# Two meetings joined by GpSimd without a drain, and the loads around a layer's last meeting moved, in a two-layer attention, retention and mixture-of-experts kernel

## The chip, the cores and the metric

The kernel runs on one core of a Trainium2 chip. The metric is device time in microseconds. The kernel before took 2461.91 us, the median of 3 runs (2460.16 to 2466.33).

## The reference, cut to what matters

```python
for l in range(DEPTH):                       # DEPTH = 2
    x, ctx = _layer(x, ctx, ...)             # x: 512 latent tokens, ctx: 256 context tokens, D = 1024
# in a layer:
h  = _modulate(x, norm_mix_w, sh_a, sc_a)    # rmsnorm(x) * w * (1 + scale) + shift
hc = _modulate(ctx, norm_mix_w, sh_ac, sc_ac)
... = project(h), project(hc)                # h @ w_in, then attention, retention, w_out
tokens = concat(_modulate(x, norm_ffn_w, sh_f, sc_f), the same of ctx)
y = _moe(tokens, ...)                        # router picks 2 of 32 experts for each token;
                                             # (silu(xb @ w_gate[e]) * (xb @ w_up[e])) @ w_down[e], by blocks of 128 rows
x = x + g_f * y[:512]; ctx = ctx + g_fc * y[512:]
```

All tensors are fp32. In `_modulate` the scale row and the norm weight enter as one factor, `w * (1 + scale)`. The rows `sh`, `sc` and `g` are there twice, one set for latent and one for context tokens. The last layer computes no context tokens behind its attention.

## The kernel before, in words

**Stages.** The kernel is written engine by engine, each with its own instruction stream and semaphores written by hand. A layer `l` has four stages: projection of the normed rows by `w_in`; neighbourhood attention; retention, output projection, router and routing tables; and the experts. Tokens stand in tiles of 128 rows in `X`: `NT` = 6 tiles (4 latent, `LAT`, and 2 context) in layer 0, 4 in layer 1's experts.

**Meetings.** At the end of each stage all five engines pass `meet`: an engine issues a drain, which waits for its own work and then adds 1 to `met`, and waits until `met` has 5 for each meeting so far. There are eight meetings. The third of a layer stands between routing and experts, the fourth between the experts and the next layer. After the fourth of layer 0, SyncE clears all semaphores of a stage (`sem_clear`, line 707) and adds to `cleared`, for which the four others wait (lines 894, 1262, 1575, 2128).

**Around the third meeting.** GpSimd gathers the rows of the first two blocks from `h_d` into `xg[0]` and `xg[1]` by indirect DMA (`gather`, lines 844 to 847), then meets. TensorE waits for the meeting, for `route_ready` and for `xg_in0`, then transposes block 0 (line 1204). SyncE loads the second expert's `w_down` behind the meeting (line 663).

**The experts.** A loop over 32 blocks, two in a turn. ScalarE makes `w_hi` (line 1548), VectorE and GpSimd make `w_lo` (lines 2082 and 885), TensorE multiplies (line 1223). The tiles `w_hi[3]` and `w_lo[3]` lie in `bc[2]` and `bc[3]`; `bc[0]` and `bc[1]` are free in this stage. Each block's rows leave by an indirect DMA to `y_d` (`store`, lines 859 to 862), the last one behind the loop. `y_out` counts the landed stores, by 16.

**Around the fourth meeting.** SyncE waits for the last store but one, loads the gates `ffn_gate` (`gb_in`), in layer 0 waits until the last matmul has used its weights, and loads four rows of the next layer's modulation into `bc[0]` to `bc[3]`, each broadcast to 128 partitions: scale and shift for latents, then for context (line 515, `load_mod`). GpSimd waits for the last store, then meets. Behind the meeting SyncE loads `normw` (line 708), and for each tile `t` the two expert rows `y1[t]` and `y2[t]` (line 711), with three pieces of `w_in` between them.

**The combination, which is the front of the next layer.** For each tile ScalarE scales `y1[t]` (line 1581), VectorE adds the second expert and multiplies by the gate (lines 2136 and 2137, then `z_gated`), GpSimd adds to `X` (line 740), ScalarE sums squares (line 1305), VectorE makes the mean (line 1743), GpSimd the power (line 745), VectorE scales the row by `bc[0]` or `bc[2]` (line 1751), GpSimd adds the shift (line 733), TensorE transposes (line 934), ScalarE and VectorE split into high and low (lines 1276 and 1759), and TensorE projects (line 978). `scale_norm_weight` (line 1739) makes `bc[0]` and `bc[2]` from scale row and `normw`, before, both at once and ahead of tile 0. In VectorE's stream the mean of tile `t - 1`, a low part of `w_in` (line 1765) and the row of tile `t - 1` stand behind line 2137 of tile `t`. In layer 1 VectorE adds to `X` itself (line 2143) and SyncE stores the output (line 719).

Of the kernel before, what the change touches and what calls it, by code (L numbers as in the profile page):

```python
# [23 lines left out]
P = 128  # L24
DEPTH, D, SEQ, CTX = 2, 1024, 512, 256
ROWS, COLS = 8, 64
KD = D // P
LAT = SEQ // P
NT = (SEQ + CTX) // P
TOK = SEQ + CTX  # L30
# [9 lines left out]
UNITS = 12  # L40
POOL_LOWS = [7, 9]
DVE_LOWS = [u for u in range(UNITS) if u not in POOL_LOWS]
N_W = 4
# [35 lines left out]
def build(nc, A):  # L79
    stack = ExitStack()  # L80
    with stack:
# [3 lines left out]
        def sem(name):  # L85
            return stack.enter_context(nc.semaphore(name))

        def dram(name, shape, dt=F32):
            return nc.dram_tensor(name, shape, dt).ap()
# [9 lines left out]
        bc = [bcs[:, i * D:(i + 1) * D] for i in range(4)]  # L99
# [47 lines left out]
        def area(off, shape):  # L147
            n = int(np.prod(shape))
            names = "abc"[:len(shape)]
            v = arena[:, off:off + n]  # L150
            if len(shape) > 1:
                pat = f"p ({' '.join(names)}) -> p {' '.join(names)}"
                v = v.rearrange(pat, **{names[i]: shape[i] for i in range(len(shape))})
            return v
# [24 lines left out]
        normw = area(QB, (D,))  # L179
# [78 lines left out]
        y1 = [area(y_at[2 * i], (D,)) for i in range(NT)]  # L258
        y2 = [area(y_at[2 * i + 1], (D,)) for i in range(NT)]
# [38 lines left out]
        y_d = dram("y_d", (2 * TOK, D))  # L298
# [7 lines left out]
        passed = sem("passed")  # L306
# [31 lines left out]
        met = sem("met")  # L338
        cleared = sem("cleared")

        def S(l, name):
            return SEMS[l if name in KEPT else None, name]

        steps = {"dve": 0, "act": 0, "pool": 0}
        meetings = {}
# [9 lines left out]
        def meet(eng, who):  # L355

            meetings[who] = meetings.get(who, 0) + 1
            eng.drain().then_inc(met, 1)  # L358
            eng.wait_ge(met, 5 * meetings[who])

        def tiles(l):

            return NT if l < DEPTH - 1 else LAT
# [126 lines left out]
        def _(sp):  # L490
# [21 lines left out]
            def load_mod(l, dst, i, q):  # L512

                src = mod_d[l][q // 2].rearrange("(j s) x -> s j x", s=32)[i, 2 * (q % 2):2 * (q % 2) + 2, :]
                return sp.dma_start(dst.rearrange("p (a b) -> p a b", a=2), src.partition_broadcast(P))

            def load_w(l, w):

                sp.dma_start(wc[w % 3], A["w_in"][l, w]).then_inc(S(l, f"wc_in{w % 3}"), 16)
# [40 lines left out]
            for l in range(DEPTH):  # L560
# [121 lines left out]
                n_pairs = sp.value_load(ints[0:1, 79:80], min_val=NE // 2, max_val=NBLK // 2 - 1)  # L682
# [14 lines left out]
                    load_mod(l, ffn_gate[i], i, 5).then_inc(S(l, "gb_in"), 16)  # L697
                if l < DEPTH - 1:

                    sp.sem_inc(passed, 1)  # L700
                    sp.wait_ge(S(l, "w_used"), 2 * n_pairs * UNITS + N_W)
                    for n, (i, q) in enumerate(((0, 1), (0, 0), (1, 1), (1, 0))):
                        load_mod(l + 1, bc[n][:, :], i, q).then_inc(S(l, "next_in"), 16)
                meet(sp, "sp")
                if l < DEPTH - 1:
                    numbers = [s_.num for (k_, _), s_ in SEMS.items() if k_ is None]
                    sp.sem_clear(range(min(numbers), max(numbers) + 1)).then_inc(cleared, 1)
                    sp.dma_start(normw, A["norm_mix_w"][l + 1].partition_broadcast(P)).then_inc(S(l, "next_in"), 16)
                for t in range(tiles(l)):
                    for k, buf in ((0, y1), (1, y2)):  # L710
                        sp.dma_start(buf[t], y_d[k * TOK + t * P:k * TOK + (t + 1) * P, :])\
                            .then_inc(S(l, f"y_in{t}"), 16)
                    if l < DEPTH - 1 and 1 <= t <= 3:

                        load_w(l + 1, t - 1)
                if l == DEPTH - 1:
                    for t in range(LAT):
                        sp.wait_ge(S(l, "comb_done"), t + 1)
# [5 lines left out]
        def _(pool):  # L724
# [4 lines left out]
            for l in range(DEPTH):  # L729
# [18 lines left out]
                n = 0  # L748
# [102 lines left out]
                pool.wait_ge(S(l, "token_ready"), 1)  # L851
                gather(0, slice(0, 1), 1)
                gather(1, slice(1, 2), 1)
                meet(pool, "pool")
                n_pairs = pool.value_load(ints[0:1, 79:80], min_val=NE // 2, max_val=NBLK // 2 - 1)

                def store(column, s, count):
# [31 lines left out]
                for s in range(2):  # L889
                    pool.wait_ge(S(l, f"xg_in{s}"), 16 * n_pairs + 16)  # L890
                pool.sem_inc(passed, 1)
                meet(pool, "pool")
                if l < DEPTH - 1:
                    pool.wait_ge(cleared, 1)
                    pool.drain()
# [371 lines left out]
        def _(act_e):  # L1267
# [40 lines left out]
            for l in range(DEPTH):  # L1308
# [23 lines left out]
                for s in range(len(slots) + 2):  # L1332
                    if s in at:
                        n = at[s]
# [163 lines left out]
                for n in range(nt + 2):  # L1498
                    if n >= 2:
                        t = n - 2  # L1500
# [37 lines left out]
                n_pairs = act_e.value_load(ints[0:1, 79:80], min_val=NE // 2, max_val=NBLK // 2 - 1)  # L1538
# [38 lines left out]

                for t in range(nt + 1):
                    if t < nt:
                        act_e.wait_ge(S(l, f"y_in{t}"), 32)  # L1580
                        act_e.activation(y1[t], y1[t], ACT.Copy, scale=wgt[:, 2 * t:2 * t + 1])\
                            .then_inc(S(l, "z_first"), 1)
                    if l < DEPTH - 1:
                        if t >= 1:
                            act_e.wait_ge(S(l, "comb_done"), t)
                        front(l + 1, t)
# [3 lines left out]
        def _(dve):  # L1590
# [144 lines left out]
            def scale_norm_weight(streams):  # L1735

                for i in streams:
                    n = 2 * i
                    link(dve.scalar_tensor_tensor(bc[n][:, :], bc[n][:, :], 1.0, normw, ALU.add, ALU.mult))
# [28 lines left out]
            def front(l, t):  # L1768

                if l and t >= 1:  # L1770

                    mean_square(l, t - 1)
                if l and t in (2, 3, 4):
                    low_wc(l, t - 2)
                if t >= 1:
                    mixer_row(l, t - 1)
                if l == 0:
                    mean_square(l, t)
                    if t in (2, 3, 4):
                        low_wc(l, t - 2)  # L1780
                if t in ((2, 3) if l == 0 else (2, 3, 4)):
                    low_h(l, t - 2)
# [8 lines left out]
            for l in range(DEPTH):  # L1791
# [268 lines left out]
                for n in range(2 * nt):  # L2060
                    c, t = divmod(n, nt)
# [16 lines left out]
                n_pairs = dve.value_load(ints[0:1, 79:80], min_val=NE // 2, max_val=NBLK // 2 - 1)  # L2078
# [48 lines left out]
                if l < DEPTH - 1:  # L2127
                    dve.wait_ge(cleared, 1)
                    dve.drain()
                    dve.wait_ge(S(l, "next_in"), 80)  # L2130
                    scale_norm_weight((0, 1))
                dve.wait_ge(S(l, "gb_in"), 32)
                for t in range(nt):
                    v = y1[t]
                    dve.wait_ge(S(l, "z_first"), t + 1)
                    link(dve.scalar_tensor_tensor(v, y2[t], wgt[:, 2 * t + 1:2 * t + 2], v, ALU.mult, ALU.add))
                    dve.tensor_tensor(v, v, ffn_gate[0 if t < LAT else 1], ALU.mult).then_inc(S(l, "z_gated"), 1)
                    if l < DEPTH - 1:

                        front(l + 1, t)  # L2140
                    else:
                        dve.wait_ge(S(l, "z_gated"), t + 1)
                        dve.tensor_tensor(X[:, t, :], X[:, t, :], v, ALU.add).then_inc(S(l, "comb_done"), 1)
# [80 lines left out]
```

## Time and profile before

| | |
|---|---|
| median of 3 runs | 2461.91 us (2460.16 to 2466.33) |
| the profiled execution, its own time | 2461.66 us |
| its span | 2459.8 us |
| TensorE busy (matmul) | 2185.3 us, 89% |
| VectorE, ScalarE, GpSimd busy | 1562.8, 1350.4, 819.3 us |
| mean granted TensorE clock | 0.94 of full speed |

How to read it: the span is the time between the first and the last record; the program's own time is 1.86 us longer. An engine's share is an average over all stages. The chain that ended last is followed back from the last instruction, at each step to what released it. "POOLq", "SPq" and "ACTq" are the queues of GpSimd, SyncE and ScalarE, in which drains, semaphore operations and DMA issues stand. POOL is GpSimd, DVE VectorE, ACT ScalarE, PE TensorE and PEld its weight load.

### The profile page before, as it was taken

The numbers are of one execution on the slowest core, as the hardware profiler recorded it, in microseconds if no ns is written. First come the engines' busy times: TensorE is split into PE (matmuls) and PEld (weight loads), VectorE is DVE, ScalarE is ACT, GpSimd is POOL, SyncE is SP. The second block draws the span as 40 slices with busy tenths as digits, with TensorE's granted clock in tenths as the row PEclk, the third lists the DMA queues.
The fourth block names the chain that finished last, engine by engine and source line by source line (L and its number), as shares of the span: only waits on it lengthen the run. The fifth ranks groups of instructions, "written<-read, shape, count | busy, mean of one in ns | idle before, by whom it ended". The sixth has DMA issues, their size and how long they took to land.

```text
span 2459.8 us, 37702 instructions
## 1 busy us (share of the span) xinstructions
PE 2185.3 (89%) x12824; PEld 1804.7 (73%) x12824; DVE 1562.8 (64%) x2276; ACT 1350.4 (55%) x1947; POOL 819.3 (33%) x636
## 2 busy tenths in 40 slices
PE   3899998889499999999962999998859999999994
PEld 1888997764378888888852889977448888888883
DVE  2433324543578888888858424255358888888885
ACT  1221224651178888888853222255128888888883
POOL 2210003450044444544525100044114445445451
PEclk6999999999689999999986999999959999999997
DMA  7265343121489999999933452432269999999983
GB/s 292 103 210 193 121 126 99 54 64 40 200 314 369 370 366 359 365 361 371 367 123 142 159 204 93 149 106 74 73 235 341 354 362 362 355 360 357 355 340 126
DMA packets 120522, 579.10 MB, mean 235 GB/s; under 512 B 23664, under 2 KB 25456, under 8 KB 97904
## 3 DMA queue, kind: packets, MB, share of 16 engines
q1 hardware_dynamic: 100848, 556.82, 61.0%
q0 software_dynamic: 19584, 21.03, 2.5%
q8 instruction: 62, 1.02, 0.2%
q14 instruction: 28, 0.23, 0.0%
HBM read 575.67 MB, written 50.86 MB: 255 GB/s over the span
## 4 chain that ended last, share of the span: by engine, by line
PE 81%; DVE 8%; POOL 3%; DMA 2%; ACT 2%; issue 2%; POOLq 1%; SPq 0%; ACTq 0%; DVEq 0%
PE PS L1223 43%; PE PS L978 20%; PE PS L1131 4%; PE PS L1250 2%; PE PS L914 2%; PE PS L1204 1%; PE PS L1007 1%; PE PS L1022 1%; PE PS L1041 1%; DVE arena L2112 1%; DVE arena L1751 1%; PE PS L1157 1%; DMA arena<-in_ada_w 1%; POOLq L358 1%; PE PS L954 1%
## 5 line engine op out<-in xcount | busy, mean ns | idle before, releaser
L1548 ACT ACTIVATE w_hi<-arena 128x1024 fp32r<-128x1024 f32 x768 | 800.5, 1062 | 109.4 <-PE PS L1223 102.6
L2082 DVE TENSOR_TENSOR w_lo<-arena,w_hi 128x1024 fp32r<-128x1024 f32 x640 | 800.2, 1307 | 26.3 <-ACT w_hi L1548 20.5
L978 PE MATMUL PS<-wc_hi,h_hi 128*128 128x256 f32 x1408 | 411.8, 292 | 27.7 <-DVE h_lo L1759 22.6
L978 PE MATMUL PS<-wc_hi,h_lo 128*128 128x256 f32 x1408 | 403.1, 286 | 0.0
L978 PE MATMUL PS<-wc_lo,h_hi 128*128 128x256 f32 x1408 | 403.1, 286 | 0.0
L885 POOL TENSOR_TENSOR w_lo<-arena,w_hi 128x1024 fp32r<-128x1024 f32 x128 | 347.0, 2711 | 116.0 <-ACT w_hi L1548 116.0
L1223 PE MATMUL PS<-w_hi,x_hi 128*128 128x512 f32 x1024 | 318.1, 392 | 4.3 <-ACT w_hi L1548 4.3
L978 PEld LDWEIGHTS PS<-wc_hi,h_hi 128*128 128x128 f32 x1408 | 274.9, 195 | 62.6 <-issue 62.6
L1223 PE MATMUL PS<-w_lo,x_hi 128*128 128x512 f32 x1024 | 317.6, 391 | 0.0
L1223 PE MATMUL PS<-w_hi,x_lo 128*128 128x512 f32 x1024 | 317.0, 391 | 0.0
L978 PEld LDWEIGHTS PS<-wc_hi,h_lo 128*128 128x128 f32 x1408 | 275.5, 196 | 0.0
L978 PEld LDWEIGHTS PS<-wc_lo,h_hi 128*128 128x128 f32 x1408 | 274.9, 195 | 0.0
L1223 PEld LDWEIGHTS PS<-w_hi,x_hi 128*128 128x128 f32 x1024 | 193.6, 189 | 45.3 <-ACT w_hi L1548 5.1
L1223 PEld LDWEIGHTS PS<-w_hi,x_lo 128*128 128x128 f32 x1024 | 193.6, 189 | 40.6
L1223 PEld LDWEIGHTS PS<-w_lo,x_hi 128*128 128x128 f32 x1024 | 193.3, 189 | 40.4
L1765 DVE TENSOR_TENSOR wc_lo<-arena,wc_hi 128x1024 fp32r<-128x1024 f32 x64 | 79.3, 1240 | 219.3 <-ACT wc_hi L1283 219.3
L859 POOL COPY tabs<-tabs 128x1 int32 (+1 forms) x68 | 48.8, 718 | 376.1 <-ACT arena L1533 365.3
L1223 PE MATMUL PS<-w_hi,a_hi 128*128 128x512 f32 x512 | 165.3, 404 | 0.0
L1223 PE MATMUL PS<-w_lo,a_hi 128*128 128x512 f32 x512 | 158.8, 391 | 0.0
L1223 PE MATMUL PS<-w_hi,a_lo 128*128 128x512 f32 x512 | 158.4, 391 | 0.0
L1283 ACT ACTIVATE wc_hi<-arena 128x1024 fp32r<-128x1024 f32 x64 | 67.4, 1055 | 108.8 <-DMA arena<-in_w_in 108.8
L1223 PEld LDWEIGHTS PS<-w_lo,a_hi 128*128 128x128 f32 x512 | 96.0, 188 | 21.3 <-DVE w_lo L2082 0.2
(214 smaller groups left out, 3005.5 us busy)
## 6 DMA issues: line engine op xcount, KB each, us to landing
arena<-in_exp_w_gate SPq DMA_DIRECT2D x64, 2048.0 KB, 10.3
arena<-in_exp_w_up SPq DMA_DIRECT2D x64, 2048.0 KB, 9.9
arena<-in_exp_w_down SPq DMA_DIRECT2D x64, 2048.0 KB, 8.8
arena<-in_w_in SPq DMA_DIRECT2D x64, 512.0 KB, 3.8
arena<-in_ada_w SPq DMA_DIRECT2D x20, 1024.0 KB, 4.9
bc<-in_ada_w SPq DMA_DIRECT2D x20, 1024.0 KB, 4.8
arena<-y_d SPq DMA_DIRECT2D x20, 512.0 KB, 8.8
arena<-in_ada_w SPq DMA_DIRECT2D x4, 2048.0 KB, 14.3
```

The lines of the kernel that those rows point to most:

```text
L358: eng.drain().then_inc(met, 1)
L859: pool.tensor_copy(y_idx[s], y_place[:, column]).then_inc(S(l, "y_idx_cp"), 1)
L885: pool.tensor_tensor(w_lo[u % N_W][:, :, :], raw(s, u), w_hi[u % N_W][:, :, :].bitcast(F32), ALU.subtract).then_inc(S(l, "wlo_pool"), 1)
L914: mm = pe.matmul(PS[7][32 * j:32 * j + 32, :], sc32[:, k, :], w[:, j, :], start=(k == 0), stop=(k == KD - 1), skip_group_check=True)
L978: mm = pe.matmul(bank[:, tile * HC:(tile + 1) * HC], x[:, kk, t * P:(t + 1) * P], y[w % 3][:, k, :], start=(kk == 0 and i == 0 and tile == 0),
L1131: mm = pe.matmul(PS[OUT_BANKS[(c * nt + t) % N_OUT]][:, :], (mixT_na, mixT)[k // 4][:, k % 4, t * P:(t + 1) * P], (wo0, wo1)[c][:, k, :], ...
L1223: mm = pe.matmul(banks[k][:, :], x[k], w[u % N_W][:, k, :], start=start and i == 0 and (k == 0 or not one), stop=stop and i == 2 and (k == ...
L1250: mm = pe.transpose(PS[4 + 3 * half][:, f % 2 * P:(f % 2 + 1) * P], act[:, f * P:(f + 1) * P], ident[:, :])
L1283: act_e.activation(wc_hi[w % 3][:, :, :], wc[w % 3], ACT.Copy).then_inc(S(l, "wch_ready"), 1)
L1548: act_e.activation(w_hi[u % N_W][:, :, :], raw(s, u), ACT.Copy).then_inc(S(l, "whi_ready"), 1)
L1765: dve.tensor_tensor(wc_lo[w % 3][:, :, :], wc[w % 3], wc_hi[w % 3][:, :, :].bitcast(F32), ALU.subtract)\
L2082: dve.tensor_tensor(dst, src, hi.bitcast(F32), ALU.subtract).then_inc(S(l, ready), 1)
```

## The change

GpSimd passes the third and the fourth meeting of each layer with `meet_landed`, an increment of `met` by its queue and the wait, with no drain. SyncE waits itself for the last store (`y_out`), loads the expert rows of tile 0, in layer 0 the norm weight, and the expert rows of tile 1, and then meets. Of the four modulation rows those of the latents (`bc[0]`, `bc[1]`) are loaded without the wait for `w_used`, right behind the gates; those of context tokens (`bc[2]`, `bc[3]`) behind the expert rows of tile 3, and they count on `y_in4`, so ScalarE's and VectorE's waits for it go from 32 to 64. The three pieces of `w_in` are issued ahead of tiles 2, 3 and 4. VectorE makes `bc[0]` behind the gate of tile 0 and `bc[2]` behind the gate of tile 4.

```diff
--- before.py
+++ after.py
@@ -358,6 +358,12 @@
             eng.drain().then_inc(met, 1)
             eng.wait_ge(met, 5 * meetings[who])
 
+        def meet_landed(pool):
+
+            meetings["pool"] = meetings.get("pool", 0) + 1
+            pool.sem_inc(met, 1)
+            pool.wait_ge(met, 5 * meetings["pool"])
+
         def tiles(l):
 
             return NT if l < DEPTH - 1 else LAT
@@ -697,22 +703,32 @@
                     load_mod(l, ffn_gate[i], i, 5).then_inc(S(l, "gb_in"), 16)
                 if l < DEPTH - 1:
 
-                    sp.sem_inc(passed, 1)
-                    sp.wait_ge(S(l, "w_used"), 2 * n_pairs * UNITS + N_W)
-                    for n, (i, q) in enumerate(((0, 1), (0, 0), (1, 1), (1, 0))):
-                        load_mod(l + 1, bc[n][:, :], i, q).then_inc(S(l, "next_in"), 16)
+                    for n, q in enumerate((1, 0)):
+                        load_mod(l + 1, bc[n][:, :], 0, q).then_inc(S(l, "next_in"), 16)
+
+                sp.sem_inc(passed, 1)
+                sp.wait_ge(S(l, "y_out"), 32 * n_pairs + 32)
+
+                def load_y(t):
+                    for k, buf in ((0, y1), (1, y2)):
+                        sp.dma_start(buf[t], y_d[k * TOK + t * P:k * TOK + (t + 1) * P, :])\
+                            .then_inc(S(l, f"y_in{t}"), 16)
+
+                load_y(0)
+                if l < DEPTH - 1:
+                    sp.dma_start(normw, A["norm_mix_w"][l + 1].partition_broadcast(P)).then_inc(S(l, "next_in"), 16)
+                load_y(1)
                 meet(sp, "sp")
                 if l < DEPTH - 1:
                     numbers = [s_.num for (k_, _), s_ in SEMS.items() if k_ is None]
                     sp.sem_clear(range(min(numbers), max(numbers) + 1)).then_inc(cleared, 1)
-                    sp.dma_start(normw, A["norm_mix_w"][l + 1].partition_broadcast(P)).then_inc(S(l, "next_in"), 16)
-                for t in range(tiles(l)):
-                    for k, buf in ((0, y1), (1, y2)):
-                        sp.dma_start(buf[t], y_d[k * TOK + t * P:k * TOK + (t + 1) * P, :])\
-                            .then_inc(S(l, f"y_in{t}"), 16)
-                    if l < DEPTH - 1 and 1 <= t <= 3:
-
-                        load_w(l + 1, t - 1)
+                for t in range(2, tiles(l)):
+                    if l < DEPTH - 1 and t < 5:
+                        load_w(l + 1, t - 2)
+                    if l < DEPTH - 1 and t == LAT:
+                        for n, q in enumerate((1, 0)):
+                            load_mod(l + 1, bc[2 + n][:, :], 1, q).then_inc(S(l, f"y_in{LAT}"), 16)
+                    load_y(t)
                 if l == DEPTH - 1:
                     for t in range(LAT):
                         sp.wait_ge(S(l, "comb_done"), t + 1)
@@ -851,7 +867,7 @@
                 pool.wait_ge(S(l, "token_ready"), 1)
                 gather(0, slice(0, 1), 1)
                 gather(1, slice(1, 2), 1)
-                meet(pool, "pool")
+                meet_landed(pool)
                 n_pairs = pool.value_load(ints[0:1, 79:80], min_val=NE // 2, max_val=NBLK // 2 - 1)
 
                 def store(column, s, count):
@@ -889,7 +905,7 @@
                 for s in range(2):
                     pool.wait_ge(S(l, f"xg_in{s}"), 16 * n_pairs + 16)
                 pool.sem_inc(passed, 1)
-                meet(pool, "pool")
+                meet_landed(pool)
                 if l < DEPTH - 1:
                     pool.wait_ge(cleared, 1)
                     pool.drain()
@@ -1577,7 +1593,7 @@
 
                 for t in range(nt + 1):
                     if t < nt:
-                        act_e.wait_ge(S(l, f"y_in{t}"), 32)
+                        act_e.wait_ge(S(l, f"y_in{t}"), 64 if l < DEPTH - 1 and t == LAT else 32)
                         act_e.activation(y1[t], y1[t], ACT.Copy, scale=wgt[:, 2 * t:2 * t + 1])\
                             .then_inc(S(l, "z_first"), 1)
                     if l < DEPTH - 1:
@@ -2127,8 +2143,6 @@
                 if l < DEPTH - 1:
                     dve.wait_ge(cleared, 1)
                     dve.drain()
-                    dve.wait_ge(S(l, "next_in"), 80)
-                    scale_norm_weight((0, 1))
                 dve.wait_ge(S(l, "gb_in"), 32)
                 for t in range(nt):
                     v = y1[t]
@@ -2137,6 +2151,12 @@
                     dve.tensor_tensor(v, v, ffn_gate[0 if t < LAT else 1], ALU.mult).then_inc(S(l, "z_gated"), 1)
                     if l < DEPTH - 1:
 
+                        if t == 0:
+                            dve.wait_ge(S(l, "next_in"), 48)
+                            scale_norm_weight((0,))
+                        if t == LAT:
+                            dve.wait_ge(S(l, f"y_in{LAT}"), 64)
+                            scale_norm_weight((1,))
                         front(l + 1, t)
                     else:
                         dve.wait_ge(S(l, "z_gated"), t + 1)
```

## Rows read from the trace of the kernel before

**Rows 1.** The page: shares of the chain that ended last, by line.

```profile
PE PS L1223 43%; PE PS L978 20%; PE PS L1131 4%; PE PS L1250 2%; PE PS L914 2%; PE PS L1204 1%; PE PS L1007 1%; PE PS L1022 1%; PE PS L1041 1%; DVE arena L2112 1%; DVE arena L1751 1%; PE PS L1157 1%; DMA arena<-in_ada_w 1%; POOLq L358 1%; PE PS L954 1%
```

**Rows 2.** The chain in order of time, third meetings: start us, us, what.

```profile
672.48 1.27 POOL arena L847
...
674.62 4.59 POOLq L358
...
679.25 1.99 PE PS L1204 x8
...
1827.30 1.15 POOL arena L847
...
1829.32 3.62 POOLq L358
...
1832.98 1.99 PE PS L1204 x8
```

**Rows 3.** The chain around layer 0's fourth meeting.

```profile
1273.12 8.70 DMA y_d<-arena,tabs
...
1282.04 5.46 POOLq L358
...
1288.67 6.29 DMA arena<-y_d
...
1294.99 1.16 ACT arena L1581
```

**Rows 4.** The chain around layer 1's fourth meeting.

```profile
2426.73 3.21 DMA y_d<-arena,tabs
...
2430.17 5.47 POOLq L358
...
2435.65 0.33 SPq L711
...
2436.03 4.46 DMA arena<-y_d
```

**Rows 5.** Queue instructions by line: count, duration ns min/median/max.

```profile
L891 POOLq EVENT_SEMAPHORE  x1: 43/43/43, 1281.9 to 1281.9; - x1
...
L895 POOLq DRAIN  x1: 46/46/46, 1287.8 to 1287.8; - x1
```

**Rows 6.** Line 847 (gather): first gather of layer 0, of layer 1, then the loop's 31.

```profile
DMA to landing us min/median/max: 4.4/4.4/4.4
...
DMA to landing us min/median/max: 3.4/3.4/3.4
...
DMA to landing us min/median/max: 2.2/6.0/7.7
```

**Rows 7.** DMA issues, last mod load and last expert row: KB each, us to landing.

```profile
bc<-mod_d SPq DMA_DIRECT2D x1, 512.0 KB, 9.0
...
arena<-y_d SPq DMA_DIRECT2D x1, 512.0 KB, 15.9
```

**Rows 8.** Timeline, 1270 to 1304 us: start, us, engine, line, op [idle before <-releaser].

```profile
1270.72 1.90 SPq L515 DMA_DIRECT2D bc<-mod_d  x4
...
1292.19 2.48 DVE L1739 SCALAR_TENSOR_TENSOR bc<-bc,arena 128x1024 f32<-128x1024 f32 x2 [23.10 <-DMA arena<-in_norm_mix_w]
...
1298.91 3.30 POOL L740 TENSOR_TENSOR X<-X,arena 128x1024 f32<-128x1024 f32 x1 [24.79 <-DVE arena L2137]
...
1300.05 3.25 DVE L2137 TENSOR_TENSOR arena<-arena 128x1024 f32<-128x1024 f32 x1
...
1303.42 0.15 DVE L1743 TENSOR_SCALAR small<-small 128x1 f32<-128x1 f32 x1
```

**Rows 9.** Timeline around tile 4, 1330 to 1333 us.

```profile
1330.43 1.22 DVE L2137 TENSOR_TENSOR arena<-arena 128x1024 f32<-128x1024 f32 x1
...
1331.58 0.14 DVE L1743 TENSOR_SCALAR small<-small 128x1 f32<-128x1 f32 x1
...
1331.80 1.46 POOL L745 TENSOR_TENSOR small<-small 128x1 f32<-128x1 f32 x1 [2.48 <-DVE small L1743]
```

## The prediction

> **What bounds the kernel now.** I read the page first, for the shares of the chain that ended last. TensorE's expert matmuls of line 1223 hold 43% of it and the projection of line 978 20%; GpSimd's drains, the queue's line 358, hold about 1% [rows 1]. 1% of 2460 is 25 us, and that is all that this part of the change can touch directly. Inside the expert loop and the projection nothing is edited, so I then read only the chain in order of time around the meetings, to see what each releases and what is late next.
>
> At both third meetings the chain runs from GpSimd's gathers through its drain to TensorE's first transposes [rows 2]. The drain takes 4.59 and 3.62 us and TensorE starts 0.04 us behind it.
>
> At the fourth meeting of layer 0 the chain is: the last store lands after 8.70 us, at 1281.82; the drain runs from 1282.04 to 1287.50; SyncE clears and issues; the two expert rows of tile 0 are there at 1294.96; ScalarE starts at 1294.99 [rows 3]. At layer 1's the same steps are a store of 3.21 us, to 2429.94, a drain of 5.47, and rows that land 4.46 us behind the second issue, at 2440.49 [rows 4]. In both the drain begins when the store has landed already, so its 5.46 us wait for nothing that the chain shows. Behind that stands a stage with VectorE and GpSimd on the chain in layer 0, and the end of the program in layer 1.
>
> **Third meetings.** Without the drain GpSimd's increment goes out at about 674.6, where the drain was issued; an increment in the same queue, just ahead of layer 0's fourth drain, took 43 ns [rows 5]. TensorE then waits for its other condition, the first gather. It was issued at 672.48 and landed 4.4 us later, at 676.9; in layer 1 1827.30 + 3.4 = 1830.7 [rows 2, 6]. TensorE started at 679.25 and 1832.98, so the gains are 2.4 and 2.3 us, 4.7 in all, and not the 8.2 of the two drains. The second gather is first wanted a block later.
>
> What moves with it: SyncE's 2 MB load of the second expert's down weights, behind the same meeting, is now issued at about 674.7, 2.2 us ahead of the first gather's landing in layer 0, and at 1829.4 in layer 1, 1.3 us ahead of it. By the time that it moves bytes the gather has a microsecond or so left. In the loop, where weight loads run all the time, a gather takes 6.0 us in the median and 7.7 at most [rows 6]. If both took 7.7, TensorE would start at 680.2 and 1835.0, 3.0 us in all later than before. Both gathers have most of their time behind them when the load starts, so I take 0.3 us off: gain 4.4, bounds -3.0 and 4.7. The Trainium skill ("DMA: Bandwidth & Descriptors", section Queues, rings and completion order) says that an engine takes turns between its queues packet by packet; by that rule the load would take every second turn from the gather, which doubles what is left of it: with 1 us left the gain of layer 0 would be 1.4 instead of 2.1. What stands behind on GpSimd is the first store with its index copy; it starts earlier by as much or more. Behind TensorE come ScalarE's high parts and the first matmul, all in the same order as before.
>
> **Fourth meeting of layer 0.** Five terms, in the order of the chain.
>
> First, the store. It takes 8.70 us here and 3.21 in layer 1 [rows 3, 4]. The difference is what runs beside it: in layer 0 SyncE issues four modulation rows of 512 KB from 1270.72 on, and the last of them needs 9.0 us, so it lands at about 1281.1, 0.7 us ahead of the store [rows 7, 8]. After the change two of them have gone 10 us earlier, behind the gates, and two come later; nothing runs beside the store. I take the price of layer 1: landed at 1273.12 + 3.2 = 1276.3, 5.5 us earlier. Bounds: 3.2 and 8.7 us.
>
> Second, the drain, 5.46 us, and SyncE's clear and `normw` ahead of the rows. SyncE issues the rows of tile 0 itself when the store has landed: first issue at 1276.4, second 0.48 later [rows 8] at 1276.9.
>
> Third, the rows' own time: 6.29 us behind the second issue in layer 0, with 512 KB of `normw` queued ahead, 4.46 in layer 1 with nothing ahead [rows 3, 4]. Now nothing is ahead: I take 4.46, landing at 1281.3; the upper bound is 6.29. Against 1294.96 that is 13.6 us.
>
> Fourth, whether anything else holds ScalarE then. Between store and meeting SyncE issues five loads of 0.48, 2.4 us, to 1278.8, and then drains and clears. Clear and two issues filled the step from 1287.50 to 1288.67 before [rows 3], so the clear is 0.2 to 0.3 us, and `cleared` is there at about 1279.3, 2 us ahead of the rows. GpSimd's second drain, behind `cleared`, took 0.05 us [rows 5], but it stood behind the slow one. If the 5.46 moves to it, GpSimd is ready at 1279.3 + 5.5 = 1284.8; it is wanted when the gate of tile 0 is done, which was 1298.9 - 1295.0 = 3.9 us behind ScalarE's start, so at 1285.2. Hidden by 0.4 us; cost nothing, at most 0.5 if the rows land earlier.
>
> Fifth, what was hidden before and is not now. `scale_norm_weight` ran while VectorE waited for the rows: 2.48 us for two, from 1292.19 to 1294.67 [rows 8]. Now each, of 1.24, stands in VectorE's stream ahead of the mean of the tile before. That mean is on the chain: at tile 1 VectorE's line 2137 ended at 1303.30 and the mean ran at 1303.42, with GpSimd idle until it came; at tile 4 line 2137 ended at 1331.65 and the mean ran at 1331.58, and GpSimd had waited 2.48 us for it [rows 8, 9]. I add both in full, 2.5 us. VectorE's line 2137 took 3.25 us beside GpSimd's line 740, against 1.22 alone [rows 8, 9]: the two take turns, so GpSimd's add cannot run under the scale either. If instead they were hidden the cost would be nothing.
>
> What the moved loads delay: the rows of tile 1 now land behind `normw` too, 1.3 to 1.8 us further from tile 0's, but VectorE takes tile 1 only behind the first scale and GpSimd's add. The `w_in` pieces come ahead of tile 2 and earlier in absolute time. The context tiles' modulation rows are asked for at tile 4, 36.7 us behind ScalarE's start, and even the slowest row load took 15.9 us [rows 7]. All hidden.
>
> Sum: 13.6 - 2.5 = 11.1. The worst of the bounds together, 5.5 less for the store and 1.8 less for the rows, is 3.8; the best, with the scales free, is 13.6.
>
> **Fourth meeting of layer 1.** No modulation rows, no scale. SyncE's first issue moves from 2435.65 to the landing of the store, 2430.0: 5.6 us. ScalarE waits for the meeting too: SyncE reaches it four issues later, at about 2432.1, and the rows land at 2434.9, so that is hidden. Behind it VectorE works through four tiles as before. Bounds 5.0 (the meeting late, below) and 5.7.
>
> **Sum.** 4.4 + 11.1 + 5.6 = 21.1 us. The profiled execution took 2461.66 us, 0.25 under the median, so 2440.6.
>
> **Rivals.** (a) The store stays slow: 8.7 us for a reason other than the modulation rows. For it: its data is layer 0's and not layer 1's. Against it: it lands 0.7 us behind them. Time 2440.6 + 5.5 = 2446.1. (b) GpSimd pays at the increment what it paid in the drain: the 5.46 us are time in which its queue cannot answer. Against it: the increment of 43 ns right ahead of the drain [rows 5]. Then the third meetings gain nothing, -4.4. SyncE's own wait still brings the rows early, and only the meeting is late: 1276.5 + 5.5, then the clear, 1282.5 against rows at 1281.3, -1.2; in layer 1 2430.0 + 5.5 = 2435.5 against 2434.9, -0.6. Time 2440.6 + 4.4 + 1.2 + 0.6 = 2446.8. (c) The gathers lose to the early weight load and the rows to the loads behind them: -2 to -5, about 2444. (d) On the other side: the context tiles' modulation rows, now queued behind 6 MB, come late at tile 4, where VectorE waits for 64 on `y_in4` and the rest of the stage waits for VectorE. It asks at about 1281.3 + 36.7 + 1.2 = 1319, and they are issued at about 1283 (1279.3 and seven issues). To bring the kernel to no gain they must land 21 us later, at 1340, and to slow it by 0.3%, which is 7.4 us and about what a measurement of this kernel can tell from no change, at 1348, 65 us behind their issue, four times the slowest row load. Time 2470 if it were so.
>
> **How the numbers follow.** My forecast 0.60, (a) 0.12, (b) 0.09, (c) 0.10, (d) 0.02; 0.07 is left for causes that no row shows, such as a TensorE clock that climbs later behind a shorter pause, of which I give 0.05 to no change and 0.02 to slower. So faster 0.91, same 0.05, slower 0.04. The range goes from all the best bounds, 4.7 + 13.6 + 5.7 = 24.0, or 2437.7, rounded down to 2437 to (b) with a little of (c), 2449; that leaves out under 2 in 10.
>
> **What would show it.** No drain of GpSimd at the third and fourth meetings. First transposes of line 1204 4.4 us behind the first gather's start, 3.4 in layer 1. The last store of layer 0 at 3 to 4 us. ScalarE's line 1581 8.3 us behind that store's start instead of 21.9, and last in layer 1 at 8.2 instead of 13.8. VectorE's first scale between lines 2137 and 2136, and line 978's first matmul on tile 4 about 2.5 us later behind line 1581's start than before. Wrong if the store stays at 8.7, if line 895 takes 5 us and GpSimd's line 740 waits for it, if a gather takes 6 us or more, or if ScalarE's last wait is for `cleared`.

## Result, and the profile after

| | before | after |
|---|---|---|
| median, runs taken with the result | 2461.03 us (2458.06 to 2466.33, 4 runs) | 2436.62 us (2434.7 to 2439.15, 4 runs) |
| span of the profiled execution | 2459.8 us | 2433.6 us |

The ratio of the times is 0.9899, 95% interval 0.9879 to 0.9919. The kernel is 24.4 us faster; 21.1 were forecast, and the time lies 0.4 us under the range that the prediction gave, 2437 to 2449. Lines have other numbers now: 515 is 521, 711 is 714, 895 is 911, 733 is 749, 740 is 756, 745 is 761, 978 is 994, 1204 is 1220, 1581 is 1597, 1739 is 1755, 1743 is 1759, 1751 is 1767, 1765 is 1781, 2136 and 2137 are 2150 and 2151.

The chain of the changed kernel around both third meetings, in order of time (start us, us, what), against [rows 2]:

```profile
668.97 4.54 DMA arena<-h_d,idx_slot
673.51 0.14 issue
673.64 1.96 PE PS L1220 x8
...
1809.52 3.32 DMA arena<-h_d,idx_slot
1812.84 0.14 issue
1812.97 1.96 PE PS L1220 x8
```

Where the drain stood there is the gather's own transfer. From the gather's issue to TensorE's transposes it is 4.67 and 3.45 us, where it was 6.77 and 5.68: 2.1 and 2.2 us gained. SyncE's 2 MB load of `w_down` is issued at 671.15, and the second gather, issued at 671.3 and so beside it, takes 7.7 us to land where it took 4.2; in layer 1 it is 7.6 us and was 3.3. TensorE wants that gather only with the second block, at 690.65, so this costs nothing here.

The same view around layer 0's fourth meeting, against [rows 3], and around layer 1's, against [rows 4]:

```profile
1266.44 3.17 DMA y_d<-arena,tabs
1269.62 0.34 SPq L714
...
1271.43 7.79 DMA arena<-y_d
1279.23 0.02 issue
1279.25 1.16 ACT arena L1597
...
1335.41 5.34 PE PS L994 x24
...
2406.01 3.22 DMA y_d<-arena,tabs
2409.23 0.02 issue
2409.24 0.34 SPq L714
2409.58 0.04 issue
2409.62 4.59 DMA arena<-y_d
...
2414.30 1.16 ACT arena L1597
```

The store of layer 0 takes 3.17 us and no longer 8.70, SyncE issues 0.01 us behind its landing, and there is no drain. The row of 7.79 us is not tile 0's but the second row load of tile 1, and the ScalarE row behind it is tile 1's. In layer 1 ScalarE starts 8.29 us behind the store's issue instead of 13.84 [rows 4].

The timeline of the changed kernel behind the store, against [rows 8, 9]:

```profile
1274.55 1.15 ACT L1597 ACTIVATE arena<-arena,small 128x1024 f32<-128x1024 f32 x1 [9.34 <-DMA arena<-y_d]
...
1277.13 1.23 DVE L2151 TENSOR_TENSOR arena<-arena 128x1024 f32<-128x1024 f32 x1
...
1278.27 1.22 DVE L1755 SCALAR_TENSOR_TENSOR bc<-bc,arena 128x1024 f32<-128x1024 f32 x1
1278.46 3.23 POOL L756 TENSOR_TENSOR X<-X,arena 128x1024 f32<-128x1024 f32 x1 [11.02 <-DVE arena L2151]
1279.25 1.15 ACT L1597 ACTIVATE arena<-arena,small 128x1024 f32<-128x1024 f32 x1 [3.56 <-DMA arena<-y_d]
1280.51 2.26 DVE L2150 SCALAR_TENSOR_TENSOR arena<-arena,small 128x1024 f32<-128x1024 f32 x1 [1.02 <-ACT arena L1597]
...
1312.10 1.22 DVE L1755 SCALAR_TENSOR_TENSOR bc<-bc,arena 128x1024 f32<-128x1024 f32 x1
1313.35 0.15 DVE L1759 TENSOR_SCALAR small<-small 128x1 f32<-128x1 f32 x1
...
1313.59 1.46 POOL L761 TENSOR_TENSOR small<-small 128x1 f32<-128x1 f32 x1 [3.75 <-DVE small L1759]
```

ScalarE takes tile 0 8.11 us behind the store's issue, where it was 21.87 [rows 3]. VectorE's first scale (1755) runs ahead of tile 1, GpSimd's add (756) waits for it, and VectorE's tile 1 (2150) waits for GpSimd: 2.26 us instead of 1.28. The second scale stands ahead of tile 3's mean, for which GpSimd now waited 3.75 us, where it was 2.48 [rows 9].

GpSimd's second drain, by line (count, duration ns), against [rows 5]:

```profile
L911 POOLq DRAIN  x1: 5617/5617/5617, 1272.7 to 1272.7; - x1
```

It took 46 ns before and takes 5.6 us now: the long drain has moved there. It ends at 1278.3; GpSimd's add was wanted at 1278.36, the end of line 2151, and started at 1278.46, 0.1 us behind it, as before (0.08). So it is hidden, and by some 0.1 us only.

**The two spans by stages.** All times in us, each from the start of one row to the start of the next.

| stretch | before | after | gain |
|---|---|---|---|
| start to layer 0's first gather (nothing edited) | 672.48 | 668.97 | 3.5 |
| first gather to transposes, layer 0 | 6.77 | 4.67 | 2.1 |
| transposes to the last store | 593.87 | 592.80 | 1.1 |
| last store to the first matmul on tile 4 | 80.49 | 68.97 | 11.5 |
| that matmul to layer 1's first gather | 473.69 | 474.11 | -0.4 |
| first gather to transposes, layer 1 | 5.68 | 3.45 | 2.2 |
| transposes to the last store | 593.75 | 593.04 | 0.7 |
| last store to ScalarE's first scaling | 13.84 | 8.29 | 5.6 |
| to the end of the span | 19.23 | 19.30 | -0.1 |

The stretch to the first matmul on tile 4 covers all six tiles, as TensorE takes tiles 4 and 5 together. The four edited places give 21.4 us. The other 4.8 of the spans' difference lie in stretches without an edited line, most of them ahead of the first gather. Whether that is the change's doing was the open question.

### The profile page after: what moved, and what is told of

The parts are those of the page before. It is cut to its first block, busy times and chain, and to the rows that moved or that the text cites. A ratio compares the mean times of both kernels' runs of the same rounds, so it can differ in the third digit from the quotient of the medians.

```text
span 2433.6 us, 37706 instructions
## 1 busy us (share of the span) xinstructions
PE 2183.6 (90%) x12824; PEld 1805.0 (74%) x12824; DVE 1561.6 (64%) x2276; ACT 1351.4 (56%) x1947; POOL 820.0 (34%) x636
## 4 chain that ended last, share of the span: by engine, by line
PE 81%; DVE 9%; DMA 3%; ACT 3%; POOL 2%; issue 2%; SPq 0%; ACTq 0%; POOLq 0%; DVEq 0%
PE PS L1239 44%; PE PS L994 21%; PE PS L1147 4%; PE PS L1266 2%; PE PS L930 2%; PE PS L1220 1%; PE PS L1023 1%; PE PS L1038 1%; PE PS L1057 1%; DVE arena L2128 1%; DVE arena L1767 1%; PE PS L1173 1%; DMA arena<-in_ada_w 1%; PE PS L970 1%; ACT arena L1489 1%
## 5 line engine op out<-in xcount | busy, mean ns | idle before, releaser
L1239 PEld LDWEIGHTS PS<-w_hi,a_lo 128*128 128x128 f32 x512 | 96.1, 188 | 21.2
```

The costliest lines, as they stand in the source:

```text
L1239: mm = pe.matmul(banks[k][:, :], x[k], w[u % N_W][:, k, :], start=start and i == 0 and (k == 0 or not one), stop=stop and i == 2 and (k == ...
```

## Experiments

In all of them "stage" is the stretch from layer 0's last store to the first matmul on tile 4, 80.5 us before and 69.0 after. The kernel before was run again beside each set: 2458.63 us (17 runs), 2458.60 (11) and 2460.02 (11) in the medians of the three sets.

**1. The changed kernel again, twice.** No edit. In the first set:

> The changed kernel again, beside five more runs of the kernel before. In the two traces at hand the edited places give 21.4 us: third meetings 2.1 and 2.2 (from the first gather's issue to TensorE's transposes 6.77 and 5.68 before, 4.67 and 3.45 after), layer 0's fourth 11.5 (from the last store's issue to the first matmul on tile 4: 80.5 before, 69.0 after), layer 1's fourth 5.6 (from the last store's issue to ScalarE's first scaling: 13.8 before, 8.3 after); but the medians are 24.4 us apart. Theory S: the 3 us left are scatter of stages that the change doesn't touch (3.5 us lie ahead of the first gather, where no line is edited), so over more runs the difference comes down to 20 to 22.5 us, ratio 0.9910 to 0.9918. Theory E: the change saves 3 us more somewhere outside the four places, so the ratio stays at 0.9895 to 0.9903 and the same stage is short again in the new trace: again some 3 us or more ahead of the first gather.

In the third set:

> The changed kernel a third time, now beside the two versions that move GpSimd's work, so that the three are compared in one set of runs. Its four places gave 21.4 and 21.4 us in two traces. If scatter of untouched stages was all that made the first comparison 24.4 us, this one lies at 20 to 22.5 us again.

Measured 2438.04 us (5 runs; ratio 0.992, 0.9907 to 0.9933) and 2437.57 (6 runs; 0.9916, 0.9899 to 0.9933): 20.6 and 22.4 us faster. The four places gave 2.2, 11.5, 2.2 and 5.6 us, 21.5, in the one trace and 2.3, 11.6, 2.1 and 5.7, 21.7, in the other. The stretch ahead of the first gather was 672.09 and 670.98 us. Over all the traces of this study it lies between 667.89 and 674.23, though no kernel edits anything in it, and the stretch from tile 4's first matmul to layer 1's gather between 473.1 and 476.3. The second theory, a saving outside the places, falls: the short stretch did not come back. What makes these stretches differ from execution to execution by 3 to 6 us stays open. TensorE's granted clock is at most a part of it: what it lacked of full speed up to 660 us, added up in pieces of 10 us, is 41 us in the shortest case (667.89) and 48.5 in the longest (674.23), but 43.7 and 43.6 in the changed kernel's two executions of 668.97 and 672.09.

**2. The drains alone.** Two lines:

```diff
-                meet(pool, "pool")
+                meet_landed(pool)
...
-                meet(pool, "pool")
+                meet_landed(pool)
```

> GpSimd joins the third and fourth meetings without a drain, nothing else. If the drains are worth what they last at the fourth meetings and what is left behind the gather's landing at the third: 2.1 + 2.2 + 5.5 + 5.5 = 15.3 us, about 2445.7 against 2461, the last store of layer 0 stays at 8 to 9 us. If GpSimd pays at its next instruction (the drain of line 895, behind the clear, takes 5 us and GpSimd's first add waits for it), layer 0's fourth meeting gives less than 5.5, down to 2. If the increment waits as the drain did, the gain is nothing.

Measured 2446.84 us (6 runs; ratio 0.9949, 0.9936 to 0.9961), 11.8 us faster. In the places the trace has 2.2 and 2.1 at the third meetings, 4.9 in layer 0's stage (75.58) and 5.4 in layer 1, 14.6 in all. That is 0.7 under the 15.3 expected, 0.4 of it by a store that took 9.06 us. The median shows 2.8 less than the places; the profiled execution, which took the median's time, has the longest stretch ahead of the first gather of all. The chain at layer 0's fourth meeting:

```profile
1272.60 9.06 DMA y_d<-arena,tabs
...
1281.81 0.06 issue
1281.87 0.03 POOLq L364
1281.91 0.22 SPq L713
...
1283.07 6.43 DMA arena<-y_d
```

GpSimd's increment and wait are one row of 0.03 us where 5.46 stood. Line 364 is `meet_landed`, 713 the clear. Here too the drain behind the clear took 5.6 us, by line:

```profile
L901 POOLq DRAIN  x1: 5617/5617/5617, 1282.2 to 1282.2; - x1
```

It was over at 1287.8, and GpSimd's add was wanted at 1293.4.

**3. The loads ahead of the meeting alone.** SyncE's part as in the change, but all four modulation rows ahead as before, and GpSimd's drains kept:

```diff
+                sp.wait_ge(S(l, "y_out"), 32 * n_pairs + 32)
+                load_y(0)
+                if l < DEPTH - 1:
+                    sp.dma_start(normw, A["norm_mix_w"][l + 1].partition_broadcast(P)).then_inc(S(l, "next_in"), 16)
+                load_y(1)
                 meet(sp, "sp")
...
-                for t in range(tiles(l)):
+                for t in range(2, tiles(l)):
```

> SyncE waits for the last store itself and loads the rows of tiles 0 and 1 and the norm weight ahead of the meeting; GpSimd drains as before, the modulation rows and both scales are as before. The rows then land while GpSimd drains, and the meeting is last: layer 1's ScalarE starts 9.0 us behind the store's issue (3.2 + 0.2 + 5.5 + 0.1) instead of 13.8, a gain of 4.8; in layer 0 VectorE starts both scales at the clear and takes tile 0 some 2.5 us later, a gain of about 5.9. Sum 10.7, time about 2450. Together with the drains alone (15.3) and the modulation rows alone (3) that is 29, and the whole change gave 21.4 in its places: loads and drains overlap by some 8 us. The rival, that the early loads are worth nothing while the drain stands, gives 2461.

Measured 2448.69 us (5 runs; ratio 0.9965, 0.9952 to 0.9978), 9.9 us faster. Layer 1 gave 4.9, as expected (4.8). The stage of layer 0 is 76.61 us, 3.9 less and not 5.9. Its timeline (1589 is ScalarE's scaling, 1747 the scales, 2144 the first line of VectorE's tile 0):

```profile
1269.78 1.00 POOL L870 DMA_INDIRECT y_d<-arena,tabs  x1 [0.88 <-POOL tabs L867]
1279.08 0.81 SPq L709 DMA_DIRECT2D arena<-y_d  x2
1279.94 0.42 SPq L714 DMA_DIRECT2D arena<-in_norm_mix_w  x1
...
1285.13 1.15 ACT L1589 ACTIVATE arena<-arena,small 128x1024 f32<-128x1024 f32 x1 [16.58 <-SPq L719]
...
1286.53 2.48 DVE L1747 SCALAR_TENSOR_TENSOR bc<-bc,arena 128x1024 f32<-128x1024 f32 x2 [20.76 <-DMA arena<-in_norm_mix_w]
...
1289.05 1.28 DVE L2144 SCALAR_TENSOR_TENSOR arena<-arena,small 128x1024 f32<-128x1024 f32 x1
```

ScalarE waited for the clear (16.58 us, put down to SyncE) with the rows landed. But VectorE, which here does both scales ahead of tile 0, waited for the norm weight, queued behind the rows: 6.6 us from issue to 1286.5, 1.4 us later than ScalarE's start. The store took 9.3 us, 0.6 more than before. These two are the 2 us that are missing.

**4. The modulation rows alone.** In two parts, with the scales behind the gates of tiles 0 and 4; meetings and row loads as before:

```diff
-                    sp.sem_inc(passed, 1)
-                    sp.wait_ge(S(l, "w_used"), 2 * n_pairs * UNITS + N_W)
-                    for n, (i, q) in enumerate(((0, 1), (0, 0), (1, 1), (1, 0))):
-                        load_mod(l + 1, bc[n][:, :], i, q).then_inc(S(l, "next_in"), 16)
+                    for n, q in enumerate((1, 0)):
+                        load_mod(l + 1, bc[n][:, :], 0, q).then_inc(S(l, "next_in"), 16)
...
```

> The modulation rows in two parts and the two scales behind the gates of tiles 0 and 4, nothing else. As forecast: the last store of layer 0 falls from 8.7 to 3.2 us, -5.5, and the scales cost 1.24 each, +2.5: 3.0 us faster, 2458, from the last store's issue to the first matmul on tile 4 77.5 us. If the store was slow for its own data it stays at 8.7, and the kernel is 2.5 us slower, 2463.5. If the scales are hidden, 5.5 faster.

Measured 2455.52 us (11 runs; ratio 0.9988, 0.9979 to 0.9997), 3.1 us faster. Its chain:

```profile
1270.00 3.17 DMA y_d<-arena,tabs
...
1273.39 5.46 POOLq L358
...
1280.02 6.04 DMA arena<-y_d
1286.09 1.16 ACT arena L1582
...
1289.89 1.15 DVE bc L1740
```

The store fell to 3.17 us with this edit alone, and the scale (1740) stands on the chain. The stage is 76.96 us, 3.5 less.

**5. Half the modulation rows beside the store.** The changed kernel, with those of context tokens back behind the last matmul:

```diff
+                    sp.sem_inc(passed, 1)
+                    sp.wait_ge(S(l, "w_used"), 2 * n_pairs * UNITS + N_W)
+                    for n, q in enumerate((1, 0)):
+                        load_mod(l + 1, bc[2 + n][:, :], 1, q).then_inc(S(l, f"y_in{LAT}"), 16)
...
```

> The changed kernel, but with the modulation rows of context tokens issued where they were before, behind the last matmul's use of its weights and so beside the last store of layer 0; only the latents' two have gone ahead. Alone, the two parts measured store landings of 3.2 us (rows in two parts) and 9.1 and 9.3 us (four rows beside it). If the store is slow by what is queued beside it, half the bytes give 5 to 6.5 us, 2 to 3 us slower than the changed kernel (2440.5 to 2441.5 if it takes 2438). If only the fourth row or some threshold made it slow, 3.2 us and no change.

Measured 2440.52 us (6 runs), 2.5 to 3.9 us above the changed kernel's three medians, and in the chain:

```profile
1266.46 5.37 DMA y_d<-arena,tabs
```

Nothing beside the store 3.2 us, 1 MB 5.4, 2 MB 8.7 to 9.3: the store is slow by what is queued beside it. The stage was 71.24 us, 2.3 longer, all of it the store.

**6. No scales.** The changed kernel without the two calls; layer 1's first norm leaves out the factor w (1 + scale) down to the plain scale row.

```diff
-                            scale_norm_weight((0,))
...
-                            scale_norm_weight((1,))
```

> The changed kernel without both scale_norm_weight calls at the layer boundary: layer 1's first norm leaves out w and 1 +. The wait for norm weight goes with them at tile 0; all loads stay. The prediction charged 2.5 us for the two. If VectorE's turn is the whole price, from the last store's issue to the first matmul on tile 4 it is 69.0 - 2.5 = 66.5 us. The rival is that tile 0's is hidden: in the changed kernel's trace the second rows of tile 1 land 4.7 us behind those of tile 0 and ScalarE waits 3.56 us for them, so VectorE is idle there; but GpSimd's add of tile 0 waited for the scale, 1.1 us, and pushed VectorE's tile 1 behind it. By that only 1.1 to 1.2 come back at tile 0 and 1.2 at tile 4, 66.6 to 66.7; with tile 0's wholly hidden 67.8.

The stage was 66.83 us, 2.0 to 2.2 less (2433.62 us, 4 runs; that is 3.0 to 4.4 us under the changed kernel's medians, which are of other sets; the stage explains 2.0 to 2.2 of it). In its timeline:

```profile
1279.49 2.34 POOL L756 TENSOR_TENSOR X<-X,arena 128x1024 f32<-128x1024 f32 x1 [11.03 <-DVE arena L2151]
1280.29 1.15 ACT L1597 ACTIVATE arena<-arena,small 128x1024 f32<-128x1024 f32 x1 [3.54 <-DMA arena<-y_d]
1281.55 1.36 DVE L2150 SCALAR_TENSOR_TENSOR arena<-arena,small 128x1024 f32<-128x1024 f32 x1 [2.15 <-ACT arena L1597]
```

Without the scale GpSimd's add takes 2.34 us and not 3.23, and VectorE's tile 1 1.36 and not 2.26. So tile 0's scale cost 0.9 us, through GpSimd, though VectorE had waited for tile 1's rows anyway; tile 4's the full 1.2. That lies between "2.5" and "tile 0's hidden".

**7. GpSimd's adds on VectorE.** Two versions of the changed kernel. In the first VectorE adds to `X` at the boundary, in the second it adds the shift as well (the lines from `if t >= 1` on):

```diff
-                        pool.wait_ge(S(l - 1, "z_gated"), t + 1)
-                        pool.tensor_tensor(X[:, t, :], X[:, t, :], y1[t], ALU.add)\
-                            .then_inc(S(l - 1, "comb_done"), 1)
...
+                    dve.wait_ge(S(l, "z_gated"), t + 1)
+                    dve.tensor_tensor(X[:, t, :], X[:, t, :], v, ALU.add).then_inc(S(l, "comb_done"), 1)
...
-                    if t >= 1:
+                    if t >= 1 and l == 0:
                         shift_row(t - 1)
...
+                if l:
+                    dve.wait_ge(S(l, "hrow_scaled"), t + 1)
+                    dve.tensor_tensor(hrow1[t % 2], hrow1[t % 2], bc[1 if t < LAT else 3][:, :], ALU.add)\
+                        .then_inc(S(l, "hrow_ready"), 1)
```

> The changed kernel with the add to X at the layer boundary on VectorE, as in the last layer, and not on GpSimd. Reason: through this stage VectorE's operations on two SBUF tensors and GpSimd's take turns (3.25 and 3.37 us beside GpSimd against 1.22 to 1.29 alone), so the stage lasts as long as the two together, and the add is 2.33 us on GpSimd, 1.22 on VectorE. If the turns are what bounds it, each of six tiles is 0.9 to 1.1 us shorter: from the last store's issue to the first matmul on tile 4 63 us instead of 69.0, time about 2432.5. If VectorE by itself is the bound, each tile is 1.2 longer: 75 us, 2445.

> The same with the shift (hrow + row of bc) on VectorE too, so that GpSimd has only the power left in this stage. The shift is 2.34 us on GpSimd, of which 1.2 lie beside VectorE's low parts from PSUM, and 1.22 on VectorE. By turns alone the two are nearly equal: within 0.3 us a tile of the run before, 61.5 to 65 us from store to tile 4, 2431 to 2434. If VectorE had slack that GpSimd's shift used, this one is up to 7 us slower than the run before.

And in the third set:

> The add to X on VectorE, again. Its stage was 4.9 us shorter than the changed kernel's (64.1 against 69.0 from the last store to tile 4); the medians said 6.6. Expected 4.5 to 6 us under the changed kernel.

> Add and shift on VectorE, again. In its trace the stage was 62.3 us, 1.8 under the version with the add alone, but its median was 2.3 us higher. If the trace is right, 1.8 us faster than the add alone, 6.7 under the changed kernel; if the median is, something behind the stage takes it back, and the stretch from tile 4's first matmul to layer 1's first gather is longer than 473 to 474.5 us.

The changed kernel's figures are of the first and third set, the others' of the second and third.

| | stage, two traces | medians, two sets | ratio to before |
|---|---|---|---|
| changed kernel | 69.02, 68.86 | 2438.04, 2437.57 | 0.992, 0.9916 |
| add on VectorE | 64.14, 64.32 | 2431.45, 2433.03 | 0.9885 (0.9868 to 0.9901), 0.9897 (0.9879 to 0.9915) |
| add and shift on VectorE | 62.31, 62.75 | 2433.77, 2431.73 | 0.9897 (0.9882 to 0.9912), 0.9887 (0.9867 to 0.9907) |

The add on VectorE is worth 4.5 to 4.9 us, 0.8 a tile, a little under the 0.9 to 1.1 expected. The shift gives another 1.6 to 1.8 in both traces; the medians of the two versions stand once the one way and once the other, so between them only the traces decide. The stretch behind the stage was 474.0 and 473.9 us with both on VectorE, so nothing there takes the gain back. Of the theories the turns hold: VectorE got six more operations of 1.2 us and the stage became shorter. Timeline of the first, third set, one tile (1762 scales the row, 749 adds the shift, 2145 adds the second expert's row):

```profile
1293.35 1.28 DVE L1762 SCALAR_TENSOR_TENSOR arena<-X,small,bc 128x1024 f32<-128x1024 f32 x1 [0.45 <-POOL small L756]
...
1294.71 2.35 POOL L749 TENSOR_TENSOR arena<-arena,bc 128x1024 f32<-128x1024 f32 x1 [1.40 <-DVE arena L1762]
1295.75 2.39 DVE L2145 SCALAR_TENSOR_TENSOR arena<-arena,small 128x1024 f32<-128x1024 f32 x1
```

The row's scaling (1762) takes 1.28 us now that no add of GpSimd's runs beside it, 3.36 in the changed kernel. What is left of the turns is line 2145, 2.39 us: it waits for the end of GpSimd's shift (1294.71 + 2.35 = 1297.06) and is done 1.08 us later. The second version removes that one. The Trainium skill ("SBUF — State Buffer", section SBUF: two separate sides) calls the shared pair of ports an exclusive lock that the first comer holds for a whole instruction; the trace agrees, as line 2145 ends 1.08 us behind the end of the shift and takes 1.28 us where it runs alone.

## Why the prediction was right in its path and wrong in its range

| step | forecast | measured |
|---|---|---|
| third meetings: the gather's landing is next | 2.4 + 2.3, less the 0.3 below | 2.1 to 2.3, and 2.1 to 2.2 |
| early weight load slows the first gather | 0.3 | issued at 671.15, 2.4 us ahead of the landing; the first gather takes 4.3 to 4.5 us against 4.4: nothing seen; the second takes 7.7 against 4.2, and nobody waits |
| layer 0's last store | 8.7 to 3.2 us | 3.17; experiments 4 and 5 show the cause |
| rows of tile 0 behind the second issue | 4.46 us | 4.5 (1270.0 to 1274.5) |
| ScalarE behind the store's issue | 8.3 us | 8.1 |
| both scales | 2.5 us | 2.0 to 2.2 |
| line 895's drain takes over the 5.46 | possible, hidden by 0.4 | it does, hidden by 0.1 |
| layer 0's fourth meeting | 11.1 | 11.5 to 11.6 |
| layer 1's fourth meeting | 5.6 | 5.6 to 5.7 |
| sum | 21.1 | 21.4, 21.5 and 21.7 in three traces |

The sum is 0.3 to 0.6 us short, nearly all of it in layer 0's fourth meeting: ScalarE started 0.2 us earlier, and the scales cost some 0.3 less. The third meetings' 4.4 came out by luck, at 4.3 to 4.5. The load took nothing from the first gather (by the turns between queues layer 0 would have given 1.4 us, and it gave 2.1 to 2.3), but at each meeting 0.14 us pass between the landing and the first transpose, which the prediction left out.

The step that failed is the last, how the numbers follow: it gave the stretches without an edit nothing, and in the two profiled executions they made up 4.8 us. It took the gain from one execution of 2461.66 us and put the low end at that minus all the best bounds, 2437.7, as if the time had no other source of movement than the edited places. The runs show two. The kernel before is at 2458.6 to 2461.0 in the medians of four sets, so the starting point stood up to 3 us high; and a median of 4 to 6 runs of one kernel moves by 1.5 us or more, with untouched stretches of single executions 3 to 6 us apart. The median of the result was the lowest of three for the changed kernel; the two others, 2438.04 and 2437.57, lie inside the range, and the interval of the result's own ratio, 0.9879 to 0.9919, is 10 us wide. That the first set fell 0.4 us outside is within this scatter. With 2 us for that below the low end the range would have held it. The prediction also named the 0.3% that a measurement can tell, 7.4 us, and used it for the chances but not for the range.

Of the rivals, (a), a store slow for its own data, falls by experiment 4. (b), an increment that waits as the drain did, falls by experiment 2; GpSimd pays later instead, at line 895, which the prediction had named beside layer 0's fourth term. (c) was not seen at the first gather and came in full at the second (7.7 and 7.6 us against 4.2 and 3.3), for which nobody waits; at the row loads it was half there: tile 1's second rows landed 4.7 us behind tile 0's, through the norm weight between them, and made ScalarE wait 3.56 us, but VectorE, with its input there at 1280.51, was held by GpSimd's add until 1281.69 in any case. (d) did not come: the context rows were issued at 1276.35 and landed 13 to 15 us later; VectorE asked for them at 1312.

The parts do not add. Drains alone gave 14.6 us in their places, loads alone 8.8 (3.9 and 4.9), rows alone 3.5, together 26.9, and the whole change 21.4 to 21.7. Loads that run ahead of the meeting use the very time in which GpSimd drained: in layer 1 5.4 and 4.9 alone, 5.6 together.

## What to carry to other kernels

A meeting costs what its last comer does minus what everybody waits for next anyway: look up the next landing before pricing a drain, and look where the drain's time goes, since at the layer's boundary it came back whole at the next drain. Issuing the loads that follow a meeting ahead of it gives nearly the same as removing the slow comer, and the two together give little more than one. Put beside the forecast's own bounds the scatter of the stages that are not edited, taken from the runs shown, before a range is written down.

## What the runs showed of the hardware

- GpSimd's drain behind its indirect DMAs took 5.46 us though the last store had landed 0.2 us before, and 5.62 us where it stood 3.1 us behind the landing (1269.6 and 1272.7 in the changed kernel); it did not shrink with time. With gathers in flight it ended 0.1 to 0.2 us behind the second one's landing (4.59 and 3.62 us). At the first two meetings of each layer it took 0.84 to 1.96 us. An increment in its queue took 0.04.
- The last indirect store of a layer, some 0.2 MB, landed in 3.2 us alone, 5.4 beside 1 MB of broadcast loads on the other queue, and 8.7 to 9.3 beside 2 MB. At the third meetings a 2 MB load issued 2.4 us ahead of a gather's landing left it where it was, and a gather issued 0.2 us behind the load took 7.7 us and not 4.2.
- Where VectorE and GpSimd both read two SBUF tensors, even a power of one column waits: GpSimd's line 761 took 0.57 us alone and 1.46 to 1.48 beside VectorE's line 1781.
